# First norm: every modulation weight is asked for ahead of x, and two projection blocks are half multiplied among the transposes

**Profile.** The page is one execution under the profiler, slowest core; times in us unless marked ns, Lnnn a source line. Parts: engine busy times, 40 slices in busy tenths (PEclk is TensorE's granted clock), DMA queues, the critical chain, the costliest instruction groups (busy, mean ns, idle before and its releaser), DMA issues. The chain is left out here.

```text
span 3537.6 us, 49455 instructions
## 1 busy us (share of the span) xinstructions
PE 3309.0 (94%) x17307; PEld 2818.3 (80%) x17307; DVE 2517.5 (71%) x5039; ACT 1197.5 (34%) x2314; POOL 1740.9 (49%) x1038
## 2 busy tenths in 40 slices
PE   4999978889989997999999799999999999999997
PEld 3888856777768887988888678888888888888885
DVE  4111046663259998988888688888888888888888
ACT  3112135551232222766776422222222222222222
POOL 2991000003215433111111277777777878777886
PEclk8999989999989998999999899999999999999998
DMA  5443210013322222666666788888888888888886
GB/s 192 128 132 107 77 49 19 12 54 102 121 89 76 78 71 99 207 249 252 244 234 241 259 267 259 276 268 268 256 273 271 266 258 275 269 265 259 275 261 206
DMA packets 406649, 668.76 MB, mean 189 GB/s; under 512 B 217936, under 2 KB 269208, under 8 KB 403616
## 3 DMA queue, kind: packets, MB, share of 16 engines
q1 hardware_dynamic: 325472, 371.35, 32.6%
q0 software_dynamic: 78656, 286.30, 24.5%
q10 hardware_dynamic: 2304, 8.39, 0.6%
HBM read 567.35 MB, written 97.55 MB: 188 GB/s over the span
## 5 line engine op out<-in xcount | busy, mean ns | idle before, releaser
L2165 PE MATMUL psum<-e_u_hi,e_w_hi 128*128 128x512 f32 x1536 | 600.3, 391 | 21.1 <-POOL e_w_lo L2389 14.3
L2166 PE MATMUL psum<-e_u_lo,e_w_hi 128*128 128x512 f32 x1536 | 599.8, 390 | 0.0
L2167 PE MATMUL psum<-e_u_hi,e_w_lo 128*128 128x512 f32 x1536 | 599.0, 390 | 0.0
L2271 DVE SCALAR_TENSOR_TENSOR acc<-e_row,e_row_weights,acc 128x1024 f32<-128x1024 f32 x256 | 483.9, 1890 | 20.3 <-DMA e_row<-in_expert_up,rows_of 11.2
L2255 DVE TENSOR_TENSOR acc<-acc,psum 128x512 f32<-128x512 f32 x508 | 336.8, 680 | 159.5 <-PE psum L2167 156.0
L2396 POOL TENSOR_TENSOR e_u_lo<-e_up,e_u_hi 128x1024 fp32r<-128x1024 f32 x128 | 383.2, 2994 | 45.0 <-ACT e_u_hi L2195 43.9
L2383 POOL DMA_INDIRECT e_row<-in_expert_up,rows_of x256 | 336.1, 1313 | 64.6 <-issue 52.8
L2165 PEld LDWEIGHTS psum<-e_u_hi,e_w_hi 128*128 128x128 f32 x1536 | 289.6, 189 | 80.7 <-POOL e_w_lo L2389 14.5
L2195 ACT ACTIVATE e_u_hi<-e_up 128x1024 fp32r<-128x1024 f32 x128 | 135.9, 1062 | 634.3 <-DMA e_up<-in_expert_up 415.3
L1865 POOL DMA_INDIRECT g_row<-in_expert_down,rows_of x96 | 110.8, 1154 | 484.8 <-DVE g_row L1836 467.7
L2167 PEld LDWEIGHTS psum<-e_u_hi,e_w_lo 128*128 128x128 f32 x1536 | 289.4, 188 | 60.6
(11 more groups left out here) (281 smaller groups left out, 7825.1 us busy)
## 6 DMA issues: line engine op xcount, KB each, us to landing
e_up<-in_expert_up SPq DMA_DIRECT2D x128, 512.0 KB
e_table<-gate_table SPq DMA_DIRECT2D x128, 384.0 KB
gate_table<-g_table SPq DMA_DIRECT2D x11, 4096.0 KB, 14.9
e_left<-gelus_ahead SPq DMA_DIRECT2D x76, 384.0 KB
e_left<-in_expert_downT SPq DMA_DIRECT2D x51, 512.0 KB
ga_downT<-in_expert_downT SPq DMA_DIRECT2D x49, 512.0 KB
gelus_ahead<-ga_gelu SPq DMA_DIRECT2D x48, 384.0 KB
pw_raw<-in_w_in SPq DMA_DIRECT2D x34, 512.0 KB
```

What stands on the lines that cost most here:

```text
L2165: nc.tensor.matmul(to, W_hi[:, q, rows], U_hi[:, q, cols], start=c == mine[0], stop=False)
L2166: nc.tensor.matmul(to, W_hi[:, q, rows], U_lo[:, q, cols], start=False, stop=False)
L2167: mm = nc.tensor.matmul(to, W_lo[:, q, rows], U_hi[:, q, cols], start=False, stop=c == mine[-1])
L2271: nc.vector.scalar_tensor_tensor(out=mine, in0=ring[r][:], scalar=weights[:, k:k + 1], in1=mine, op0=ALU.mult, op1=ALU.add).then_inc(r_use ...
```

**Old kernel.**

| what | us |
|---|---|
| median of 3 runs (lowest to highest) | 3544.52 (3543.44 to 3546.12) |
| the profiled execution, its span | 3539.33, 3537.6 |
| busy in the span: PE, DVE, POOL, ACT | 3309.0, 2517.5, 1740.9, 1197.5 |
| stage `first_norm`, up to its last `hT_lo` | about 63.4 |
| first product of the projections begins | 70.56 |
| one split of a block: `pw_hi` on ACT, `pw_lo` on DVE | 1.06, 1.23 |
| PE busy in the stretch 92 to 440 | all of it, at granted clock 1.00 |
| GpSimd's modulation sums, busy in 300 to 400 | 0 (over by then) |

**Task.**

```python
c_act = jax.nn.silu(c)
mod = c_act @ w_ada[l] + b_ada[l]                 # (1024) @ (1024 x 6144)
sh1, sc1, gt1, sh2, sc2, gt2 = jnp.split(mod, N_MOD, axis=-1)
h = _modulate(_rmsnorm(x, norm_mix_g[l]), sh1, sc1)   # rmsnorm(x) * g * (1 + sc1) + sh1
proj = h @ w_in[l]                                # (1024 x 1024) @ (1024 x 4360)
...
```

**Modification.** All eight slabs of `w_ada` are queued ahead of x. Behind the first four tiles of x the first block of `w_in` is queued, behind the last four the second. Both are split in `first_norm`: block 0 on ACT ahead of the affine units and on DVE after unit 0, block 1 after units 3 and 6. The DVE scaling of tiles 4 to 7 moves behind unit 2. PE multiplies both blocks with the first 512 tokens between the transposes of units 4 to 15, into PSUM banks 0 and 2; the units turn through banks 4 to 7 instead of 0 to 5. Stage `projections` starts its loads at block 2 and multiplies blocks 0 and 1 with the second half of the tokens alone.

```diff
@@ NormEnd @@
-    def scalar(self, act):
+    def scalar(self, act, between=None):
...
+            if between:
+                between(u)
...
@@ first_norm @@
-    BANKS = 6
+    BANKS = 4
...
+    w_first = a.w_in[0, :, 0:2 * P].rearrange("(k p) (c n) -> c p k n", p=P, n=P)
...
-            for k in range(2):
+            for k in range(KT):
                 load_w(k)
             for i in range(GRP):
                 load_x(i)
-            for k in range(2, 4):
-                load_w(k)
+            sp.dma_start(t.pw_raw[:, 0], w_first[0]).then_inc(t.pw_landed[0], 16)
             for i in range(GRP, TT):
                 load_x(i)
-            for k in range(4, KT):
-                load_w(k)
+            sp.dma_start(t.pw_raw[:, 1], w_first[1]).then_inc(t.pw_landed[1], 16)
...
+            def split(u):
+                act.wait_ge(t.pw_landed[u], 16)
+                nc.scalar.activation(t.pw_hi[:, u], t.pw_raw[:, u], ACT.Copy).then_inc(t.pw_hi_done, 1)
+            split(0)
             act.wait_ge(cols, 3)
-            end.scalar(act)
+            end.scalar(act, lambda u: split(1) if u == 3 else None)
...
-                if k == 3 or k == 7:
-                    scale(k // 4)
+            means(0)
+            scale(0)
             dve.wait_ge(summed, 1)
...
-            end.vector(dve)
+            means(1)
+
+            def rest(u):
+                dve.wait_ge(t.pw_hi_done, u + 1)
+                nc.vector.tensor_tensor(t.pw_lo[:, u], t.pw_raw[:, u], t.pw_hi[:, u].bitcast(F32), ALU.subtract) \
+                    .then_inc(t.pw_lo_done, 1)
+
+            def between(u):
+                if u == 0:
+                    rest(0)
+                if u == 2:
+                    scale(1)
+                if u == 6:
+                    rest(1)
+            end.vector(dve, between)
...
-            for u in range(BANKS):
-                end.turn(pe, u)
             pe.wait_ge(step, 2 * KT)
...
+            def product(u, k):
+                out = quarters(m.psum[:, 2 * u])
+                pe.wait_ge(t.pw_lo_done, u + 1)
+                pe.wait_ge(end.lo_dve, k + 1)
+                nc.tensor.matmul(out, t.pw_hi[:, u, k], cols_of(t.hT_hi, k, 0), start=k == 0, stop=False)
+                nc.tensor.matmul(out, t.pw_hi[:, u, k], cols_of(t.hT_lo, k, 0), start=False, stop=False)
+                nc.tensor.matmul(out, t.pw_lo[:, u, k], cols_of(t.hT_hi, k, 0), start=False, stop=k == KT - 1)
+            for u in range(BANKS):
+                end.turn(pe, u)
             for u in range(BANKS, end.UNITS):
                 end.turn(pe, u)
+                if u < 12:
+                    product(0, u - 4)
+                else:
+                    product(1, 2 * (u - 12))
+                    product(1, 2 * (u - 12) + 1)
@@ projections @@
-            peeled(sp, 0, NQ, 2, load_q)
+            looped(sp, 2, NQ - 2, 2, load_q)
...
             def q_step(g, u):
-                split(g + 1, 1 - u)
+                if not (isinstance(g, int) and g == 0):
+                    split(g + 1, 1 - u)
...
-            split(0, 0)
...
-            looped(dve, 0, FL, 2, rest)
+            looped(dve, 2, FL - 2, 2, rest)
...
-                for h in range(NH):
+                for h in range(1 if isinstance(g, int) and g < 2 else 0, NH):
```

More of the change, by code:

```diff
@@ L172, with __init__ @@
     GRP = TT // NH
-    def __init__(self, nc, m, t, name, which, rows, scaled, banks, kb):
+    def __init__(self, nc, m, t, name, which, rows, scaled, banks, kb, bank0=0):
         self.nc, self.m, self.t, self.which = nc, m, t, which
-        self.rows, self.scaled, self.banks = rows, scaled, banks
+        self.rows, self.scaled, self.banks, self.bank0 = rows, scaled, banks, bank0
         self.full = m.at(name + "full", [P, self.FULL, HALF], kb)
@@ L190, in turn @@
         for i in range(self.GRP):
-            mm = self.nc.tensor.transpose(self.m.psum[:, u % self.banks, i * P:(i + 1) * P],
+            mm = self.nc.tensor.transpose(self.m.psum[:, self.bank0 + u % self.banks, i * P:(i + 1) * P],
                                           self.rows[self.GRP * g + i][:, k * P:(k + 1) * P], self.t.ident[:])
         mm.then_inc(self.turned, 1)
-    def scalar(self, act):
+    def scalar(self, act, between=None):
         t = self.t
@@ L201, in scalar @@
                 act.wait_ge(self.lo_dve, u - self.FULL + 1)
-            self.nc.scalar.activation(self.full[:, u % self.FULL], self.m.psum[:, u % self.banks], ACT.Identity,
+            self.nc.scalar.activation(self.full[:, u % self.FULL], self.m.psum[:, self.bank0 + u % self.banks],
+                                      ACT.Identity,
                                       bias=t.shift[:, self.which, k:k + 1], scale=t.gain[:, self.which, k:k + 1]) \
@@ L233, in first_norm @@
     acc = m.at("fn_acc", [P, 2, D], 148)
[L234 to L239, removed]
+    junk = m.at("fn_junk", [P, 2, D], 188)
+    sig = m.at("fn_sig", [P, KT], 196)
+    ssq = m.at("fn_ssq", [P, TT], 196.25)
+    std = m.at("fn_std", [P, TT], 196.5)
+    rstd = m.at("fn_rstd", [P, TT], 196.75)
+    rows = m.at("fn_rows", [9 * KT, P], 197)
     x_landed = [m.sem(f"fn_x_landed{i}") for i in range(TT)]
@@ L254, in first_norm @@
     scaled = m.sem("fn_scaled")
-    end = NormEnd(nc, m, t, "fn_", 0, [x[:, i] for i in range(TT)], scaled, BANKS, 168)
+    end = NormEnd(nc, m, t, "fn_", 0, [x[:, i] for i in range(TT)], scaled, BANKS, 180, bank0=4)
     GRP = end.GRP
+    w_first = a.w_in[0, :, 0:2 * P].rearrange("(k p) (c n) -> c p k n", p=P, n=P)
     with nc.Block() as block:
@@ L286, in _ @@
             act.wait_ge(cturned, 1)
-            nc.scalar.activation(t.cols[:], m.psum[:, 6, 0:9 * KT], ACT.Copy).then_inc(columns, 1)
+            nc.scalar.activation(t.cols[:], m.psum[:, 3, 0:9 * KT], ACT.Copy).then_inc(columns, 1)
             act.wait_ge(columns, 1)
@@ L299, in _, with means @@
                     .then_inc(root, 1)
+            def split(u):
+                act.wait_ge(t.pw_landed[u], 16)
+                nc.scalar.activation(t.pw_hi[:, u], t.pw_raw[:, u], ACT.Copy).then_inc(t.pw_hi_done, 1)
+            split(0)
             act.wait_ge(cols, 3)
-            end.scalar(act)
+            end.scalar(act, lambda u: split(1) if u == 3 else None)
         @block.vector
         def _(dve):
-            def scale(g):
+            def means(g):
                 c = slice(GRP * g, GRP * g + GRP)
@@ L309, in scale @@
                 nc.vector.tensor_scalar(ssq[:, c], ssq[:, c], 1.0 / D, EPS, ALU.mult, ALU.add).then_inc(mean, 1)
+            def scale(g):
+                c = slice(GRP * g, GRP * g + GRP)
                 dve.wait_ge(root, g + 1)
@@ L332, in _ @@
                                                        in1=acc[:, j], op0=ALU.mult, op1=ALU.add).then_inc(step, 1)
-                if k == 3 or k == 7:
-                    scale(k // 4)
+            means(0)
+            scale(0)
             dve.wait_ge(summed, 1)
-            nc.vector.tensor_tensor(t.shift[:, 0], m.psum[:, 7, 0:KT], t.bcol[:, 0:KT], ALU.add).then_inc(cols, 1)
-            nc.vector.tensor_tensor(t.gain[:, 0], m.psum[:, 7, KT:2 * KT], t.bcol[:, KT:2 * KT], ALU.add) \
+            nc.vector.tensor_tensor(t.shift[:, 0], m.psum[:, 1, 0:KT], t.bcol[:, 0:KT], ALU.add).then_inc(cols, 1)
+            nc.vector.tensor_tensor(t.gain[:, 0], m.psum[:, 1, KT:2 * KT], t.bcol[:, KT:2 * KT], ALU.add) \
                 .then_inc(cols, 1)
@@ L347, in _ @@
             pe.wait_ge(small, 64)
-            nc.tensor.transpose(m.psum[:, 6, 0:9 * KT], rows[:], t.ident[0:9 * KT, 0:9 * KT]).then_inc(cturned, 1)
-            for u in range(BANKS):
-                end.turn(pe, u)
+            nc.tensor.transpose(m.psum[:, 3, 0:9 * KT], rows[:], t.ident[0:9 * KT, 0:9 * KT]).then_inc(cturned, 1)
             pe.wait_ge(step, 2 * KT)
@@ L353, in _ @@
                 for k in range(KT):
-                    mm = nc.tensor.matmul(m.psum[:, 7, j * KT + k:j * KT + k + 1], acc[:, j, k * P:(k + 1) * P],
+                    mm = nc.tensor.matmul(m.psum[:, 1, j * KT + k:j * KT + k + 1], acc[:, j, k * P:(k + 1) * P],
                                           t.ones[:, 0:1], start=True, stop=True)
             mm.then_inc(summed, 1)
+            def product(u, k):
[7 more added lines that the diff above has]
+                end.turn(pe, u)
             for u in range(BANKS, end.UNITS):
                 end.turn(pe, u)
+                if u < 12:
[3 more added lines that the diff above has]
+                    product(1, 2 * (u - 12) + 1)
 def three_pass(nc, out, l_hi, l_lo, r_hi, r_lo, steps):
@@ L370, in projections @@
 def projections(nc, m, t, a):
-    raw = m.at("pw_raw", [P, 2, KT, P], 156)
-    w_hi = m.at("pw_hi", [P, 2, KT, P], 164, F32R)
-    w_lo = m.at("pw_lo", [P, 2, KT, P], 172, F32R)
+    raw, w_hi, w_lo = t.pw_raw, t.pw_hi, t.pw_lo
     adaw = m.at("p_adaw", [P, 2, D], 180)
@@ L381, in projections @@
     bfl = t.bfl
-    landed = [m.sem(f"p_w_landed{i}") for i in range(2)]
```

(10 more changed lines are left out.)

**Predicted.** The kernel was taken as bound by when PE gets through its first projection blocks; these would be through at 71.5 + 10.9 = 82.4 us instead of 93.8, 11 us less, giving 3534 us, range 3528 to 3541.

**Outcome.** Change in run time: -0.44%.

| | before | changed |
|---|---|---|
| first timing, 5 runs each | 3543.84 (3543.43 to 3546.12) | 3528.33 (3525.05 to 3533.03) |
| ratio, 95% interval | | 0.9956 [0.9943, 0.9969] |
| timed again, 14 and 5 runs | 3545.88 (3540.34 to 3552.57) | 3529.51 (3528.18 to 3535.51) |
| ratio, 95% interval | | 0.9957 [0.9941, 0.9974] |
| the profiled execution, its span | 3539.33, 3537.6 | 3530.77, 3529.0 |

Faster by 15 to 16 us. The two profiled executions lie only 8.6 us apart, so their ends say less than the medians.

The account below looks back on a forecast made before the run.

Parts of the forecast that it names:

- The bare gap: Between the norm's end and the projections: about 7 us for the first block's load and split would be removed.
- 48 products off the path: Start of the projections: 48 of the first 96 products removed behind the norm, 10.9 us at the full clock.
- The start of the units: In the norm: x lands last, its second half near 43.5 us, so unit 0 starts at 47 us, as before.
- the sum: First two blocks through at 71.5 + 10.9 = 82.4 us, before at 70.56 + 1.4 + 21.8 = 93.8: 11 us less.
- The other two terms ahead of unit 0: In the norm: DVE's sums end near 31 us, and their reduction on PE near 38 instead of 46.8.
- The length of the units: Norm's units: DVE gets 5.6 us more, ending near 68.5; PE with 48 products ends the stage near 70.5 us.
- The forecast's worst case: x lands 4 us later, PE stays at low clock through the units; stage ends past 83 us, time 3547 us.
- The low clock: Start of the projections: about 1.4 us that the first products lost to the low clock may go too.

**Why the prediction was right, and which step was mis-sized.**

**What was said.** The kernel would fall from 3544.5 to 3534 us (3528 to 3541), since the first two blocks would be through PSUM 11 us earlier. Measured: 3528.33 us, ratio 0.9956 [0.9943, 0.9969], 0.3 us inside the low edge of that range; the two blocks were through 17.75 us earlier (copied out at 76.42 us and not at 94.17). Direction and mechanism held; the head gained half as much again as forecast. That the time still lay in the range is partly luck: 3544.5 less 17.75 would be 3526.8, below it, and what brought the time back in is a loss behind the projections that the forecast did not have.

**Main cause.** PE work moved to where PE was waiting. With both blocks loaded and split in the norm but none of their products made there, they were through at 88.44 us; with the products of one block made there at 83.11; with both at 76.42. So 12.0 of the 17.75 us come from 48 products that PE makes between transposes, while DVE sets most of the pace. The norm itself grew by only 1.5 us for them. The rest is the order of the transfers with the scaling placed later (3.2 us when done alone) and the early load and split (2.5 us on top). The parts lean on each other: with the transfers and the scaling put back into the old order and all else kept, the two blocks were through at 84.23 us, 7.8 later than with the full change and not 3.2.

**The bare gap, and 48 products off the path: right.** From the norm's end to the first product it took 7.2 us before and 0.9 us after. 48 products at 0.227 us are the 10.9 us forecast.

**The start of the units: mis-sized, and the step that failed.** The forecast put unit 0 at 47 us, "as now", with the second half of x landed near 43.5 us, behind a block of narrow rows. It started at 41.54 us. The last tile of x had landed by 39.10 us, where ACT's last square began, 4.4 us sooner than forecast; from there to unit 0 it took 2.4 us, and 3.5 had been allowed. Of the 6.35 us by which the head's gain (17.75) exceeded the sum (93.8 - 82.4 = 11.4), 5.5 are this term. The transfers of the norm ran at nearly one high rate, and the block's 512-byte rows cost little. This is the DMA view of the changed kernel, 0 to 45 us in 40 slices of 1.1 us (busy tenths and rate):

```profile
DMA  0000189999999999999999999999999999960000
GB/s 0 0 0 4 29 160 415 415 437 430 415 437 430 415 437 430 415 437 408 430 415 415 437 382 411 411 408 378 313 343 408 411 408 403 311 153 0 0 0 0
```

403 to 437 GB/s in most slices; 313 and 343 in the two near 33 us, where block 0 comes. In the kernel with the new order but without early blocks the last square began 1.3 us sooner:

```profile
37.82 1.04 ACT L297 ACTIVATE fn_junk<-fn_x 128x1024 f32<-128x1024 f32 x1
```

So block 0 delayed it by 1.3 us. The other two terms ahead of unit 0 were near: DVE's sums ended at 29.5 us (31 forecast), the reduction at 36.5 (38).

The Trainium skill, DMA: Bandwidth & Descriptors, section Specifications, gives an HBM limit of about 358 GB/s per core and 435 GB/s for the fabric. This case's trace stands above the first and at the second: 437 GB/s at most, from HBM to SBUF, with one core at work.

**The length of the units: right.** 23.5 us from unit 0 to the stage's end were forecast, 22.8 measured. DVE's three added operations (2.9 and 2 x 1.2 us) are in it, and PE set the pace at the end, not DVE, as forecast: ACT waited 1.0 us for the transposes of each of the last units, and leaving out block 1's products ended the stage 1.6 us earlier. The forecast's worst case counted 60 transposes beside the products; 16 of the 64 are made before unit 0, which leaves 48.

**The low clock: right.** The forecast said that 1.4 us lost at the low clock at the start of the projections "may go too"; 1.5 went. PE paid its slow start inside the norm instead, as the timeline of the changed kernel shows:

```profile
47.40 0.63 PE L387 MATMUL psum<-hT_lo,pw_hi 128*128 128x512 f32 x1
47.83 0.63 PE L388 MATMUL psum<-hT_hi,pw_lo 128*128 128x512 f32 x1
...
49.53 0.40 PE L387 MATMUL psum<-hT_lo,pw_hi 128*128 128x512 f32 x1
49.77 0.39 PE L388 MATMUL psum<-hT_hi,pw_lo 128*128 128x512 f32 x1
```

The first two begin 0.43 us apart, the last two 0.24: the rate changes near 49.4 us, 4.7 us after the first product, at a time when DVE has the scaling of x to do. From 65.24 us on 48 products took 11.2 us, 0.3 over the full rate. In the kernel before, the 96 products took 23.6 us, 1.8 over it, in the first profile, and 23.7 in the second: 1.5 us more than the 0.3 that are left. In the kernel that loaded and split both blocks in the norm but made no products there, they took 24.7 us, 2.9 over it. So keeping PE at work through the last units was worth 2.6 us against that kernel.

**The rest of the kernel: not in the sum.** The forecast carried the head's gain to the end unchanged. Of 17.75 us (19.3 in a second pair of profiles), 15.5 and 16.4 arrived in two timings. The later stage that routes the tokens took 384.7 or 384.8 us and not 379.7 or 381.3, in two profiles of each kernel, and the same 384.6 to 384.9 in the three other kernels that load blocks early. (Attention took 292.4 and 293.6 us and not 290.1 and 292.8, no more than it wavers.) In one place a DVE operation with both inputs in SBUF takes 0.29 us when it begins just ahead of a GpSimd operation and 2.33 us when it begins just behind. In the changed kernel this delay is followed 12 us later by a second one of the same kind, and together they leave DVE 4.7 us behind, of the stage's 5.1. Why every kernel with early blocks runs into the first, and none of the others does, stays open.

The Trainium skill, SBUF — State Buffer, section Who interferes with whom, says that a DVE instruction with two SBUF inputs contends with a GpSimd instruction that reads SBUF, and that the one that issues second blocks until the first is done. The trace agrees: 0.29 us when DVE is first, an end within 0.14 us of GpSimd's when it is second.

**What to carry to other kernels.**

Where one stage is paced by DVE and the next by PE, look for products whose operands are complete before the first stage ends, and make them between its transposes: 48 products made the norm 1.5 us longer here, and the next stage had its first two blocks 12.0 us sooner. Load their weights early, but behind what the chain needs first, and price a load by the rate of the stretch it joins, not by how long one takes alone at the start of a stage: 512 KB delayed what followed by 1.3 us in the full stretch, while alone, in the kernel before, they took 3.9 us from issue (64.26) to the start of the split (68.19). Judge such a change by a mark at the end of its own stretch: 17.75 us stood clear there, when single executions of an unchanged kernel spread over 11 us.

**What the runs showed of the hardware.**

- The granted clock of a stretch and the pace of products can disagree. Between 44 and 49 us the record of the changed kernel says 1.00 (stretch below), and yet products begin 0.43 us apart, as they do at 0.50 in the kernel before. The start-to-start time is the safer measure.

```profile
44.00:49.00 5.00, 4.33 (x15) 3.54 (x15) 4.90 (x10) 3.33 (x5) 0.00 (x0) 1.00 0.00 2
```

The Trainium skill, TensorE: Matmul & The Clock Gate, section Wait — 56ns, not 53.3ns?, gives 426.7 ns from start to start for 512 columns at 1.2 GHz and 215.7 ns at 2.4 GHz. The first agrees with the 0.43 us here; the full pace measured is slower, 0.227 us for these fp32r products. The section Seeing it yourself of the same page of the Trainium skill warns that the clock's trace events have been seen to be unreliable, which this stretch bears out.

- How long PE was slow at the start of the projections varied, by the distance of the products: 3.4 us in both profiles of the kernel before, 5.7 us where no products stood in the norm, 5.8 where only the order was changed, 6.1 where one block's products stood in the norm.
- A load that nothing hides can make its stage waver: in two profiles of the kernel before, the first split of the projections waited 7.01 and 8.35 us for it, and the end of the head moved by 1.6 us. With the load hidden in the norm it moved by 0.1 in two profiles.
- One unchanged kernel gave profiled executions of 3539.33 and 3550.27 us, with attention 2.7 and the gate table 3.8 us apart.
